# The grouped attention's scores, turned probabilities and outputs take their PSUM banks from a turn of eight in place of seven

## The diff under test

`Banks` gets all eight banks; a `take` without a list of banks still goes round the first seven. The grouped attention passes a list of eight, so that the bank of the modulation's sums joins the turn there. Ahead of it TensorE waits for ScalarE's copy of the last sums made in that bank. The turn of eight has a counter of its own, which starts at bank 0.

```diff
     def take(self, key, among=None):
-        among = among or tuple(range(len(self.tiles)))
+        among = among or tuple(range(NBANKS))
...
+EIGHT_BANKS = (0, 1, 2, 3, 4, 5, 6, 7)
 FIVE_BANKS, TWO_BANKS = (0, 1, 2, 3, 4), (5, 6)
...
-        self.banks, self.mod_bank = Banks(banks[:NBANKS]), banks[7]
+        self.banks, self.mod_bank = Banks(banks), banks[7]
...
-        return Attention("g", units, HD ** -0.5, False, a["probs"], a["turned"], 2, 1, 1)
+        return Attention("g", units, HD ** -0.5, False, a["probs"], a["turned"], 2, 1, 1, EIGHT_BANKS)
...
-                banks = [take(("scores", tag, i, h)) for h in range(len(u.heads))]
+                banks = [take(("scores", tag, i, h), a.among) for h in range(len(u.heads))]
...
-                banks = [take(("turn", tag, j, h)) for h in range(len(u.heads))]
+                banks = [take(("turn", tag, j, h), a.among) for h in range(len(u.heads))]
...
-                bank = take(("out", tag, j))
+                bank = take(("out", tag, j), a.among)
...
+        pe.wait_ge(*k.mod_act.at(("batch", 3)))
         attention(k.grouped_attention(), [k.mix_dve.at(("rotated", 9)), k.evac_act.at(("av", 0, 3))])
```

More of the change, by code:

```diff
@@ L296, with __init__ @@
 class Attention:
-    def __init__(self, tag, units, scale, causal, probs, turned, lag, behind, every):
+    def __init__(self, tag, units, scale, causal, probs, turned, lag, behind, every, among=None):
         self.tag, self.units, self.scale, self.causal = tag, units, scale, causal
         self.probs_t, self.turned_t, self.lag, self.behind, self.every = probs, turned, lag, behind, every
+        self.among = among
         self.steps = len(units) + lag + behind + 1
```

## The program it belongs to

```python
def sdpa(q, k, v):
    s = jnp.einsum('bkgqd,bksd->bkgqs', q, k).astype(jnp.float32) * ATTN_SCALE
    p = jax.nn.softmax(s, axis=-1).astype(v.dtype)
    return jnp.einsum('bkgqs,bksd->bkgqd', p, v)

def gqa_mixer(h_ctx, h_lat, w_qkv, g_q, g_k, w_out, cos, sin, need_ctx):
    ...
    y_ctx = merge(sdpa(qc, kc, vc)) if need_ctx else None

    k_all = jnp.concatenate([kc, kl], axis=2)
    v_all = jnp.concatenate([vc, vl], axis=2)
    ...
    ob = lax.map(lambda qq: sdpa(qq, k_all, v_all), qb)
    ...

def second_block(...):
    for i in range(DEPTH_2):
        mod_l = (silu_c @ w_mod[i] + b_mod[i])[:, None, :]
        mod_c = (silu_cc @ w_mod[i] + b_mod[i])[None, None, :]
        ...
            y_c, y_l = gqa_mixer(h_c, h_l, attn_w_qkv[j], attn_g_q[j], attn_g_k[j], attn_w_out[j],
                                 cos, sin, not last)
```

## Baseline

| what | value |
|---|---|
| median of 3 runs | 3365.23 us |
| the profiled execution's own time | 3365.01 us |
| its span in the profile | 3363.7 us |
| granted TensorE clock, mean | 0.958 |
| PE busy | 3075.3 us (91%) |
| DVE busy | 2060.9 us (61%) |
| ACT busy | 1437.1 us (43%) |
| first scores of the grouped attention, start | 2403.4 us |
| its last scores, start | 2504.4 us |

### One profiled run, no edit

One profiled execution on the slowest core, in us unless ns is written; L12 is line 12 of the kernel. 1 busy time (PEld: TensorE's weight loads), 2 busy tenths in 40 slices (PEclk: granted clock), 3 DMA queues, 4 the chain that ended last, 5 costly groups with the idle time before them and its releaser, 6 DMA issues. The chain is left out here.

```text
span 3363.7 us, 44305 instructions
## 1 busy us (share of the span) xinstructions
PE 3075.3 (91%) x18282; PEld 2539.3 (75%) x18282; DVE 2060.9 (61%) x3120; ACT 1437.1 (43%) x2249; POOL 0.2 (0%) x4
## 2 busy tenths in 40 slices
PE   6899987999997998999989699998889999988899
PEld 6799987788995666787874568787657787765799
DVE  5658757456855656767642577675556667646655
ACT  5446555255645434313242542233553323253544
POOL 0000000000000000000000000000000000000000
PEclk9899998999998998999999799999999999989899
DMA  6445553564553213555426145553103455231464
GB/s 202 126 151 163 175 176 112 170 187 127 172 166 112 64 46 99 163 175 166 166 78 147 47 134 172 159 172 97 51 11 109 163 173 165 94 99 38 131 185 155
DMA packets 231546, 445.51 MB, mean 132 GB/s; under 512 B 15697, under 2 KB 52817, under 8 KB 231345
## 3 DMA queue, kind: packets, MB, share of 16 engines
q1 hardware_dynamic: 228736, 438.23, 41.8%
q10 hardware_dynamic: 2608, 4.46, 0.4%
HBM read 432.21 MB, written 1.05 MB: 129 GB/s over the span
## 5 line engine op out<-in xcount | busy, mean ns | idle before, releaser
L1807 DVE TENSOR_TENSOR wlo_t<-raw_t,whi_t 128x1024 fp32r<-128x1024 f32 (+2 forms) x640 | 753.3, 1186 | 917.0 <-ACT whi_t L1155 916.2
L1155 ACT ACTIVATE whi_t<-raw_t 128x1024 fp32r<-128x1024 f32 (+2 forms) x640 | 652.4, 1027 | 1195.8 <-PE bank L712 1128.3
L710 PE MATMUL bank<-xn_hi,whi_t 128*128 128x256 f32 (+1 forms) x2720 | 925.9, 340 | 89.7 <-DVE xn_lo L2374 35.4
L711 PE MATMUL bank<-xn_lo,whi_t 128*128 128x256 f32 (+1 forms) x2720 | 911.0, 335 | 0.0
L712 PE MATMUL bank<-xn_hi,wlo_t 128*128 128x256 f32 (+1 forms) x2720 | 909.7, 334 | 0.0
L710 PEld LDWEIGHTS bank<-xn_hi,whi_t 128*128 128x128 f32 x2720 | 525.0, 193 | 177.3 <-issue 68.3
L711 PEld LDWEIGHTS bank<-xn_lo,whi_t 128*128 128x128 f32 x2720 | 525.8, 193 | 53.6 <-issue 2.2
L712 PEld LDWEIGHTS bank<-xn_hi,wlo_t 128*128 128x128 f32 x2720 | 525.0, 193 | 54.4
L710 PE MATMUL bank<-mlp_hi,whi_t 128*128 128x512 f32 (+1 forms) x1024 | 373.2, 364 | 0.0
L712 PE MATMUL bank<-mlp_hi,wlo_t 128*128 128x512 f32 (+1 forms) x1024 | 371.3, 363 | 0.0
L711 PE MATMUL bank<-mlp_lo,whi_t 128*128 128x512 f32 (+1 forms) x1024 | 371.3, 363 | 0.0
(11 more groups left out here) (413 smaller groups left out, 3978.8 us busy)
## 6 DMA issues: line engine op xcount, KB each, us to landing
bg_t<-in_w_mod SPq DMA_DIRECT2D x192, 512.0 KB, 4.0
raw_t<-in_w_mlp_in SPq DMA_DIRECT2D x128, 512.0 KB, 4.8
raw_t<-in_w_mlp_out SPq DMA_DIRECT2D x128, 512.0 KB, 4.8
raw_t<-in_ffn_w_up SPq DMA_DIRECT2D x80, 512.0 KB, 4.5
raw_t<-in_gla_w_in SPq DMA_DIRECT2D x48, 512.0 KB, 3.7
raw_t<-in_ffn_w_down SPq DMA_DIRECT2D x44, 512.0 KB, 4.7
raw_t<-in_xattn_wkv SPq DMA_DIRECT2D x32, 512.0 KB, 4.6
raw_t<-in_od_w_in SPq DMA_DIRECT2D x24, 512.0 KB, 4.2
```

What stands on the lines that cost most here:

```text
L710: nc.tensor.matmul(out, hi[:, kk - k0, col], x_hi, start=start, stop=False)
L711: nc.tensor.matmul(out, hi[:, kk - k0, col], x_lo, start=False, stop=False)
L1155: nc.scalar.activation(k.pair[s % NPAIR][0][:, 0:size], k.raw[s % NRAW][:, 0:size], ACT.Copy).then_inc(*k.w_hi.up(s))
L1807: nc.vector.tensor_tensor(lo, k.raw[s % NRAW][:, 0:size], hi.bitcast(F32), ALU.subtract).then_inc(*k.w_lo.up(s))
```

## On the chip

New time over old: 0.994, so faster.

The changed kernel takes 3344.16 us (median of 5 runs, 3340.11 to 3355.12), the kernel before 3367.09 us in 5 runs (3361.70 to 3369.27). The ratio is 0.994, 95% interval [0.9928, 0.9951]: 16.5 to 24.2 us less.

What follows compares the result with a forecast made beforehand. A ring of waits, no full engine, was taken to bound the grouped attention; 21.3 us of go_lo waits less 6 us of new waits saves 15 us, perhaps 17, giving about 3349.5 us, range 3342 to 3359.

Steps and rivals of the forecast that it cites:

- a ring of bank, scores and VectorE: Grouped attention: waits set the pace, no engine full; VectorE's next maximum awaits freed bank and scores; four units 13.17 us.
- The eighth bank takes that wait away: Grouped attention: scores need banks ScalarE frees a step earlier, so they run ahead; TensorE's go_lo wait was 21.3 us.
- One new wait: Grouped attention: turning of unit i-2 waits for the old output's bank, once in four units; 0.8 us, 6 us over eight rounds.
- the other three steps: Grouped attention, remaining steps of each four units: TensorE's work is longer than VectorE's step.
- a way to no gain: Grouped attention: turn and output wait for ScalarE each unit, denser matmuls cost clock behind; 3366 us; within 0.2% given 0.10.
- The sum, 21.3 - 6 = 15 us: Grouped attention: go_lo wait of 21.3 us goes, new wait of 6 us comes, so 15 us go.
- the 17: Grouped attention: perhaps 17 us saved, where the wait list has missed some waits.
- The time, 3349.5 us: Whole kernel: stage end moves forward by the saving, nothing after changes length; 0.47% less, range 3342 to 3359 us.
- The added wait for the modulation's copy: TensorE's added wait on the modulation's copy: long fulfilled; no size given.
- Denser matmuls might cost granted clock: Layers behind the grouped attention: denser matmuls cost granted clock; part of the no-gain case ending at 3366 us.

## Afterwards

### Why the time fell, and where the prediction was off

The kernel became faster, 3367.09 to 3344.16 us by the medians, because TensorE no longer waits for VectorE's last instruction of a step before it makes the next scores. In the grouped attention each unit takes five PSUM banks in a fixed order. With seven in the turn the scores of unit i get the bank of the output of unit i-5, which VectorE frees at the very end of its step i-1, by subtracting the output's high half; then TensorE makes the scores while VectorE waits for them. TensorE lost 21.3 us to that wait. With eight banks the scores get the banks of the turned probabilities of unit i-4, which ScalarE has long copied, and the wait is gone; two others of 7.0 us together, 6.2 us more than before, stand in its place. Four units took 13.17 us before and 10.87 after, the stage 108.8 and 91.7 us.

Point by point:

- *What bounded the stage: a ring of bank, scores and VectorE, no full engine.* Right, and shown from both sides. With a turn of six banks, which like seven gives the scores that output's bank, the kernel took 3365.54 us against 3365.78 us before. With the seven banks of before and only the freeing of that bank moved ahead of VectorE's scaling of the probabilities, it took 3351.62 us, 0.44% less.
- *The eighth bank takes that wait away.* Right: no scores wait for the output's subtraction any more. With everything of the change but the count (seven banks, the modulation's among them) it took 3365.58 us.
- *One new wait, 0.8 us in a round of four units, when the turning needs the old output's bank, since VectorE's step of 2.67 us is longer there than TensorE's work; in the other three steps TensorE's work is the longer.* The size is right, the kind is not: there are two new waits in a round. The turning does wait for the old output's bank, but only 0.44 us. Just before it, after the second long scores, the output waits 0.46 us for ScalarE's copy of the turned probabilities, since ScalarE makes two long exponentials first (1.36 us). Together they are 0.90 us a round against 0.8 forecast. The timeline shows why the sum holds all the same: VectorE's step still takes 2.67 us without a stop, 2457.39 to 2460.06, so what TensorE had not waited for ScalarE it would have waited for VectorE. That reading is argued from the rows; no run took the wait for ScalarE away. The prediction had named this waiting for ScalarE only as a way to no gain, in each unit; it comes in one of four. In the other three steps TensorE had no gap, as forecast.
- *The sum, 21.3 - 6 = 15 us, perhaps 17 where the wait list has missed some waits.* TensorE's idle time fell by 15.1 us (21.3 gone, 6.2 come), as summed. The reason for the 17 does not hold: the listed waits of 21.3, 3.0, 0.8 and 0.8 us make up the idle time of the stage before, 25.8 us, to 0.1 us, so none was missed. The stage's 17.1 us come near the 17 by luck. The other 2.0 us are busy time, 83.0 before and 81.0 after, which the sum put at nothing; about 1.5 of them are matmuls that ran at a granted clock of 0.50 late in the stage before (last section).
- *The time, 3349.5 us.* It was 3344.16 us by the median, inside the range of 3342 to 3359. The forecast saving was too small, though: 15.7 us from 3365.23 us, just under the interval of the comparison, 16.5 to 24.2 us. The stage's 17.1 us lie inside that interval, near its low end. Whether the change brings anything beyond the stage these runs can't tell; behind the stage the two profiles agree (851.5 and 851.7 us).
- *The added wait for the modulation's copy is long fulfilled.* Right: without it the kernel took 3345.72 us and the stage 91.8 us, with it 3344.16 and 91.7.
- *Denser matmuls might cost granted clock.* They did not: in the stage it was 0.97 before and 0.98 after, behind it 0.96 in both. The fall that there was lay in the kernel with the gaps, late in the stage.

The Trainium skill ("Perfetto Trace Analysis", section "Optimization Strategy") says that the same gap coming back for a stretch on the engine that should be saturated can mean that too little SBUF or PSUM is there for the next tile. The trace agrees: gaps of 0.90, 1.60 and 0.63 us came back in every four units, and a bank more removed them and left two of 0.46 and 0.44 us. The Trainium skill's same page (section "Matmul Optimizations") advises to use all eight PSUM banks. In this case six and seven banks took the same time (3365.54 and 3365.78 us), eight took 0.6% less, and seven with an earlier release 0.44% less.

### What to carry to other kernels

Where buffers go round in a fixed order, count back by the number of buffers to see which earlier tile's release each new tile waits for, and when in the releasing engine's step that release comes. Here one buffer fewer, six for seven, changed nothing, since the late release stayed in the ring, and one more, eight for seven, took it off the scores. Moving the release forward within the step brought 13.0 of the 17.1 us of the stage without a buffer. Then count round again with the new number, through every engine of the ring, since another release can become the new wait, as ScalarE's copy and the turning's bank did here.

### What the runs showed that had not been expected

TensorE's busy time for the same 705 recorded matmuls of the stage fell from 83.0 to 81.0 us when its gaps went. About 1.5 us of that is granted clock. In the kernel before, the clock fell from its level of 2.4 GHz to that of 1.2 GHz for some 3.4 us late in the stage (0.83 in the mean of 2501 to 2502 us, 0.50 for the next 3 us, 0.96 in the one after). In this row of 2502 to 2505 us the length is followed by the busy times as above, and the granted clock is the third figure from the end:

```profile
2502.00:2505.00 3.00, 3.00 (x17) 1.69 (x15) 1.41 (x6) 2.16 (x7) 0.00 (x0) 0.50 0.00 0
```

The same eight turns, at the high level and there:

```profile
2461.72 1.09 PE L762 MATMUL bank<-con_t,gprobs 128*128 128x128 f32 x8
...
2501.23 1.60 PE L762 MATMUL bank<-con_t,gprobs 128*128 128x128 f32 x8
```

From 2501.23 to the output at 2506.02 us TensorE worked for 4.79 us. Three rounds earlier (2461.72 to 2465.69) the same work took 3.97 us, of which 0.63 us was the wait for go_lo: 1.45 us more busy time, but only about 0.8 us more in all, as the slower matmuls filled a gap that TensorE would have waited anyway. So an estimate for the part of the 17.1 us that is not the clock's is some 16.3 us.

All six profiles have one such low stretch in the first 10 us of the stage. Further ones are in the three with the old wait alone: one in the kernel before, and two each with six banks and with seven of which one is the modulation's. In these last two the stage is longer than before by 0.9 us (109.7 us). The two kernels with eight banks and the one with seven and the earlier release have none. Ahead of the fall at about 2501.7 us TensorE had stood idle for 1.60 us, but so it had in the rounds before, without a fall. Whether the gaps bring it about is not shown.

Ahead of the stage the two profiled executions differ by 7.0 us (2403.4 and 2410.4 us) with the same instructions, at a granted clock of 0.96 and 0.95. That is 41% of what the change gained in its stage, so a change of half a per cent is better read from its stage's length than from two spans.
